# One layer of a hybrid encoder on eight cores: a projection tile moved between the last experts, own rows picked on TensorE, indexer keys stacked, more tiles outside the ring

## The diff under test

1. The last tiles. `ple_proj`'s first 128 rows are a tile of their own ahead of the gate tiles, in the ring; TensorE multiplies it just before the last pick. The second 128 rows are loaded in two column halves of 512 KB, the last two loads, and used after the gate in two halves, each in a bank of its own (0 and 5). The final product of each half waits for its half alone. The gate's tiles 0 to 7 are in the ring, 8 to 15 beside it. The late loads wait for VectorE's 31st pick where they waited for TensorE's 30th.
2. TensorE makes 12 products of 128 x 128 into a spare bank before the last pick, 3 after it and 2 before the gate. ScalarE runs a one-column sigmoid before the gate is done.
3. The own rows are no longer loaded (256 KB); TensorE picks them from the token tiles with a 0/1 matrix (32 KB more of constants). Their sum of squares, norm and transposes move behind the transposes of x and into the first key head.
4. The indexer keys' weights lie as [high 64 | low 64], so one product with x_hi and one with x_lo give both parts in 128 rows; VectorE adds the two halves. It was four products of 64 rows for each chunk.
5. Query tiles 9, 10 and 11 are loaded beside the ring.

```diff
-EARLY = 9
+EARLY = 8
+WARM = 12
+TILES += [("proj", 0)]
 TILES += [("gate", k) for k in range(KC)]
-TILES += [("proj", k) for k in range(2)]
+TILES += [("proj", k) for k in (1, 2)]
-LATE = [("gate", k) for k in range(EARLY, KC)] + [("proj", 0), ("proj", 1)]
+LATE = [("gate", k) for k in range(EARLY, KC)] + [("proj", 1), ("proj", 2)]
+IN_FREED = [("query", k) for k in (9, 10, 11)]
+BESIDE = IN_YT + IN_STAGE + IN_LATER + IN_FREED + LATE
...
-            load("xq", H[:, :], d["xq"])
...
+                if (kind, k) == IN_FREED[0]:
+                    sp.wait_ge(tile_used, used(("v", 15)))
                 if (kind, k) == LATE[0]:
+                    sp.wait_ge(u_used, LATE_FROM + 1)
+                if (kind, k) == LATE[2]:
                     sp.wait_ge(v_used, LATE_FROM)
-                if (kind, k) == LATE[-1]:
+                if (kind, k) == LATE[-2]:
                     sp.wait_ge(v_used, LATE_FROM + 1)
...
+            nc.scalar.activation(SIGWARM, ONES, ACT.Sigmoid)
...
-            dve.wait_ge(tile_used, used(("proj", 1)))
             for j in range(2):
+                dve.wait_ge(tile_used, used(("proj", j + 1)))
                 dve.wait_ge(sig_ready, j + 1)
-                seq(nc.vector.tensor_tensor(SIG[:, HALF[j]], SIG[:, HALF[j]], ps[0][:, HALF[j]], ALU.mult))
+                seq(nc.vector.tensor_tensor(SIG[:, HALF[j]], SIG[:, HALF[j]], ps[PROJBANK[j]][:, 0:BW // 2], ALU.mult))
...
+            for b in range(B4):
+                for kt in range(TT):
+                    ins = mm(blocks(7, b), OWN[:, kt, :], XTOK[:, kt, BW * b:BW * (b + 1)], start=kt == 0, stop=kt == TT - 1)
+            ins.then_inc(own_mm, 1)
...
-                    pe.wait_ge(hi_ready, first + u + 1)
-                    for k, c in chunks:
-                        mm(dst, WH[:, u, c], XH[:, k, :], start=k == 0, stop=False)
-                        mm(dst, WH[:, u, c], XL[:, k, :], start=False, stop=False)
                     pe.wait_ge(lo_ready, first + u + 1)
-                    for k, c in chunks:
-                        mm(dst, WL[:, u, c], XL[:, k, :], start=False, stop=False)
-                        ins = mm(dst, WL[:, u, c], XH[:, k, :], start=False, stop=k == KC - 1)
+                    for i in range(4):
+                        k, w = 4 * u + i, WH[:, u, 2 * IDIM * i:2 * IDIM * (i + 1)]
+                        mm(dst, w, XH[:, k, :], start=k == 0, stop=False)
+                        ins = mm(dst, w, XL[:, k, :], start=False, stop=k == KC - 1)
...
+            def project_half(w, k, j):
+                for b in range(B4):
+                    ins = mm(blocks(PROJBANK[j], b, BW // 2), PLET[:, k, :], w[:, BW // 2 * b:BW // 2 * (b + 1)], start=k == 0, stop=k == 1)
+                return ins
+
+            def keep_awake(n):
+                for _ in range(n):
+                    mm(ps[WARMBANK][:, 0:P], IDENT, IDENT, start=True, stop=True)
+
             for g in range(PICKS):
+                if g == PICKS - 1:
+                    first = tile("proj", 0)
+                    project_half(first[:, 0:D // 2], 0, 0)
+                    project_half(first[:, D // 2:D], 0, 1).then_inc(tile_used, 1)
+                    keep_awake(WARM)
...
+            keep_awake(3)
             pe.wait_ge(h3_ready, 1)
...
             sum_squares(1)
+            keep_awake(2)
...
-            for k in range(2):
-                project(tile("proj", k), PLET[:, k, :], 0, k == 0, k == 1).then_inc(tile_used, 1)
+            for j in range(2):
+                project_half(tile("proj", 1 + j), 1, j).then_inc(tile_used, 1)
```

More of the change, by code:

```diff
@@ L105 @@
 IN_LATER = [("v", 14), ("v", 11), ("v", 15), ("out", 8), ("out", 9), ("out", 10)]
-BESIDE = IN_YT + IN_STAGE + IN_LATER + LATE
+IN_FREED = [("query", k) for k in (9, 10, 11)]
+BESIDE = IN_YT + IN_STAGE + IN_LATER + IN_FREED + LATE
 IN_RING = [tile for tile in TILES if tile not in BESIDE]
@@ L113 @@
 for _name, _w in (("ident", P), ("sum4", P), ("fold", Q), ("freq", 1), ("ifreq", 1),
-                  ("rank", PK), ("ones", 1), ("mhalf", 1)):
+                  ("rank", PK), ("ones", 1), ("mhalf", 1), ("own", TT * Q)):
     CONST_COLS[_name] = slice(_at, _at + _w)
@@ L173, in layer_kernel @@
     IDENT, ONES, SUM4, FOLD = (const(n) for n in ("ident", "ones", "sum4", "fold"))
-    RANK = const("rank")
+    RANK, OWN = const("rank"), const("own").rearrange("p (k q) -> p k q", k=TT)
     MHALF = const("mhalf")
@@ L188, in pick_slot @@
         return n % SLOTS
-    areas = [cut(ytreg, j * D, D) for j in range(2)] + [cut(stage, 2 * D, D)] + [cut(later, j * D, D) for j in range(6)]
+    areas = [cut(ytreg, j * D, D) for j in range(2)] + [cut(stage, 2 * D, D)] + [cut(later, j * D, D) for j in (0, 1, 2, 3, 4, 5, 0, 1, 2)]
     areas += [cut(ytreg, j * D, D) for j in range(2)]
-    areas += [PICKED[pick_slot(LATE_FROM - 3 + j // 2)][:, j % 2 * D:(j % 2 + 1) * D] for j in range(len(LATE) - 2)]
+    freed = [PICKED[pick_slot(LATE_FROM - 3 + j // 2)][:, j % 2 * D:(j % 2 + 1) * D] for j in range(len(LATE) - 3)]
+    areas += freed[:-1] + [freed[-1][:, j * D // 2:(j + 1) * D // 2] for j in range(2)]
     AREA = dict(zip(BESIDE, areas))
@@ L209, in split_tile, with split_part @@
         return ("ki", 0) if h == INDEX_KEYS else ("k", h)
-    def split_width(h):
-        return KC * IDIM // PARTS if h == INDEX_KEYS else PW
+    def split_part(h, u):
+        n = KC * IDIM // PARTS if h == INDEX_KEYS else PW
+        w = ring[:, RING_POS[split_tile(h)] % RING, n * u:n * (u + 1)]
+        if h == INDEX_KEYS:
+            both = WH[:, u, :].rearrange("p (i e c) -> p i e c", i=4, e=2)
+            return w.rearrange("p (i c) -> p i c", i=4), both[:, :, 0, :], both[:, :, 1, :]
+        return w, WH[:, u, :], WL[:, u, :]
     ANG = cut(ytreg, 0, NTAB)
@@ L254, in layer_kernel @@
     GSUM = SMALL[:, 32:34]
+    SIGWARM = SMALL[:, 43:44]
     EPSX = SMALL[:, 22:24]
@@ L273, in layer_kernel @@
     PEERBANK = 4
+    PROJBANK = (0, 5)
+    WARMBANK = 6
     tile_loaded = [sem(f"tile_loaded{s}") for s in range(RING)]
@@ L280, in layer_kernel @@
     xg_ready, xh_ready, xl_ready = sem("xg_ready"), sem("xh_ready"), [sem(f"xl_ready{kt}") for kt in range(TT)]
-    names = ("const gains xq xtok0 xtok1 pos adm bias gainf subk ple".split())
+    names = ("const gains xtok0 xtok1 pos adm bias gainf subk ple".split())
     loaded = {n: sem("loaded_" + n) for n in names}
-    ssq_ready, ssx_ready, sumq_mm = sem("ssq_ready"), sem("ssx_ready"), sem("sumq_mm")
+    own_mm, own_ready, ssq_ready, ssx_ready, sumq_mm = sem("own_mm"), sem("own_ready"), sem("ssq_ready"), sem("ssx_ready"), sem("sumq_mm")
     own_normed, own_tr, hnq_ready = sem("own_normed"), sem("own_tr"), sem("hnq_ready")
@@ L353, in _ @@
                     sp.wait_ge(part_used, PARTS * len(SPLIT))
+                if (kind, k) == IN_FREED[0]:
+                    sp.wait_ge(tile_used, used(("v", 15)))
                 if (kind, k) == LATE[0]:
+                    sp.wait_ge(u_used, LATE_FROM + 1)
+                if (kind, k) == LATE[2]:
                     sp.wait_ge(v_used, LATE_FROM)
-                if (kind, k) == LATE[-1]:
+                if (kind, k) == LATE[-2]:
                     sp.wait_ge(v_used, LATE_FROM + 1)
                 if (kind, k) in BESIDE:
-                    sp.dma_start(AREA[kind, k], d["w_" + kind][k]).then_inc(beside_loaded[kind, k], 16)
+                    src = d["w_proj"][1][:, (k - 1) * D // 2:k * D // 2] if kind == "proj" else d["w_" + kind][k]
+                    sp.dma_start(AREA[kind, k], src).then_inc(beside_loaded[kind, k], 16)
                     continue
@@ L389, in _ @@
             pool.wait_ge(loaded["const"], 16)
-            inv_sqrt(RSTDQ, VARQ, (varq_ready, 1), rstdq_ready)
             for f in range(4):
@@ L402, in _ @@
                     pool.wait_ge(hi_ready, PARTS * TURN[h] + u + 1)
-                    n = split_width(h)
-                    w = ring[:, RING_POS[split_tile(h)] % RING, n * u:n * (u + 1)]
-                    nc.gpsimd.tensor_tensor(WL[:, u, 0:n], w, WH[:, u, 0:n].bitcast(F32), ALU.subtract).then_inc(lo_ready, 1)
+                    w, high, low = split_part(h, u)
+                    nc.gpsimd.tensor_tensor(low, w, high.bitcast(F32), ALU.subtract).then_inc(lo_ready, 1)
                 if h == 0:
+                    inv_sqrt(RSTDQ, VARQ, (varq_ready, 1), rstdq_ready)
                     inv_sqrt(RSTDX, VARX, (varx_ready, 1), rstdx_ready)
@@ L429, in high_parts @@
             def high_parts(h):
-                n, wide = RING_POS[split_tile(h)], split_width(h)
+                n = RING_POS[split_tile(h)]
                 act.wait_ge(tile_loaded[n % RING], 16 * (n // RING + 1))
@@ L435, in high_parts @@
                         act.wait_ge(part_used, PARTS * (TURN[h] - 1) + u + 1)
-                    nc.scalar.activation(WH[:, u, 0:wide], ring[:, n % RING, wide * u:wide * (u + 1)], ACT.Copy).then_inc(hi_ready, 1)
-            act.wait_ge(loaded["xq"], 16)
```

(74 more changed lines are left out.)

## The computation

```python
hn = rms_norm(h, norm_mix)
qa, ka, va, qb, kb, vb, qi, ki, wi = split(hn @ w_in)
out_a = chunked_relpos_attention(rms(qa), rms(ka), va, rel_bias)      # 8 heads
# the indexer (16 query heads of 64, one key head of 64) picks the 64 best keys of each query
out_b = dsa_attention(rope(rms(qb)), rope(rms(kb)), vb, rope(qi), rope(ki), wi)   # 8 heads
h = h + concat([out_a, out_b]) @ w_out
h = h + peer_ffn(rms_norm(h, norm_ffn))      # 8 heads x 16 experts of each token, gathered u and v rows
gate = sigmoid(rms_norm(h, norm_ple) @ ple_gate)
h = h + gate * (p @ ple_proj)                # p: 256 wide, so ple_proj is 2 tiles of 128 x 2048
```

## Baseline

| | us |
|---|---|
| median of 3 runs | 555.26 (555.26 to 556.84) |
| the profiled execution's own time | 555.66 |
| its span, slowest core (others 548.0 to 552.2) | 554.1 |
| PE busy | 336.7 (61%) |
| DVE busy | 187.4 (34%) |
| POOL busy | 150.6 (27%) |
| ACT busy | 93.0 (17%) |
| share of DMA in the chain that ended last | 51% |
| share of PE in it | 34% |
| moved by DMA | 182.76 MB, 329 GB/s of reads over the span |

### Its profile

The page is one execution under the profiler, slowest core; times in us unless marked ns, Lnnn a source line. Parts: engine busy times, 40 slices in busy tenths (PEclk is TensorE's granted clock), DMA queues, the critical chain, the costliest instruction groups (busy, mean ns, idle before and its releaser), DMA issues.

```text
span 554.1 us, 7184 instructions; the slowest of 8 cores (548.0 to 554.1 us)
## 1 busy us (share of the span) xinstructions
PE 336.7 (61%) x2620; PEld 199.7 (36%) x2620; DVE 187.4 (34%) x337; ACT 93.0 (17%) x217; POOL 150.6 (27%) x117
## 2 busy tenths in 40 slices
PE   2899998899999998966555003322232233323387
PEld 2778767785898875812002000000000000000031
DVE  0910521341252863100000763335433443443311
ACT  2532325342242312100011001000000000000001
POOL 0883665642154630000000121133221221320000
PEclk9799999998999999986575555555555555555567
DMA  8999999999979999999999999999999999999994
GB/s 221 355 337 342 335 343 310 337 335 349 343 229 334 339 344 341 346 326 329 342 345 343 343 348 335 315 344 341 338 344 338 348 350 344 344 347 345 334 342 163
DMA packets 21604, 182.76 MB, mean 330 GB/s; under 512 B 2673, under 2 KB 3217, under 8 KB 3649
## 3 DMA queue, kind: packets, MB, share of 16 engines
q1 hardware_dynamic: 16674, 115.01, 61.4%
q0 software_dynamic: 4608, 67.11, 35.3%
q10 hardware_dynamic: 288, 0.18, 0.2%
HBM read 182.03 MB, written 0.26 MB: 329 GB/s over the span
## 4 chain that ended last, share of the span: by engine, by line
DMA 51%; PE 34%; DVE 6%; issue 4%; ACT 2%; POOL 1%; SPq 0%; ACTq 0%; DVEq 0%; POOLq 0%
DMA later<-in_uv,expert_index 30%; DMA ring<-in_w_query 10%; DMA ring<-in_w_k 9%; PE bank L900 6%; PE bank L1017 6%; PE bank L962 4%; PE bank L966 4%; PE bank L963 4%; DVE later L864 3%; PE bank L1044 3%; PE bank L1181 2%; DMA gains<-in_gains 2%; PE bank L932 1%; PE bank L922 1%; POOL w_lo L405 1%
## 5 line engine op out<-in xcount | busy, mean ns | idle before, releaser
L405 POOL TENSOR_TENSOR w_lo<-ring,w_hi 128x512 fp32r<-128x512 f32 (+1 forms) x68 | 90.3, 1350 | 76.5 <-ACT w_hi L436 75.7
L1181 PE MATMUL bank<-later,work 128*32 128x512 f32 x160 | 38.7, 1057 | 112.7 <-DVE work L867 112.7
L900 PE MATMUL bank<-ring,own_t 128*32 128x512 f32 x416 | 62.9, 726 | 20.8 <-DMA ring<-in_w_query 15.2
L382 POOL DMA_INDIRECT later<-in_uv,expert_index x20 | 29.7, 1487 | 158.5 <-PE bank L1181 93.6
L962 PE MATMUL bank<-x_hi,w_hi 128*128 128x256 f32 x256 | 68.0, 296 | 6.1 <-ACT w_hi L436 6.1
L864 DVE SCALAR_TENSOR_TENSOR later<-later,work 128x2048 f32<-128x2048 f32 x20 | 45.9, 2296 | 63.0 <-DMA later<-in_uv,expert_index 63.0
L963 PE MATMUL bank<-x_lo,w_hi 128*128 128x256 f32 x256 | 66.4, 290 | 0.0
L1181 PEld LDWEIGHTS bank<-later,work 128*32 128x32 f32 x160 | 4.6, 140 | 145.4 <-issue 145.4
L962 PEld LDWEIGHTS bank<-x_hi,w_hi 128*128 128x128 f32 x256 | 51.1, 200 | 9.1 <-issue 9.1
L1181 PE MATMUL bank<-stage,work 128*32 128x512 f32 x96 | 23.2, 1057 | 49.6 <-DVE work L867 49.6
L436 ACT ACTIVATE w_hi<-ring 128x512 fp32r<-128x512 f32 (+1 forms) x68 | 38.9, 612 | 86.3 <-DMA ring<-in_w_k 55.4
(11 more groups left out here) (196 smaller groups left out, 332.9 us busy)
## 6 DMA issues: line engine op xcount, KB each, us to landing
ring<-in_w_k SPq DMA_DIRECT2D x16, 1024.0 KB, 24.6
ring<-in_w_q SPq DMA_DIRECT2D x16, 1024.0 KB, 24.2
ring<-in_w_query SPq DMA_DIRECT2D x16, 1024.0 KB, 29.0
ring<-in_w_v SPq DMA_DIRECT2D x12, 1024.0 KB, 22.4
ring<-in_w_out SPq DMA_DIRECT2D x11, 1024.0 KB, 19.3
ring<-in_w_gate SPq DMA_DIRECT2D x9, 1024.0 KB, 28.6
ring<-in_w_idx SPq DMA_DIRECT2D x8, 1040.0 KB, 27.0
later<-in_w_v SPq DMA_DIRECT2D x3, 1024.0 KB, 17.0
```

What stands on the lines that cost most here:

```text
L382: nc.gpsimd.indirect_dma_start(PICKED[pick_slot(n)], None, d["uv"], bass.IndirectOffsetOnAxis(ap=IDX[:, n:n + 1], axis=0)).then_inc(picked ...
L405: nc.gpsimd.tensor_tensor(WL[:, u, 0:n], w, WH[:, u, 0:n].bitcast(F32), ALU.subtract).then_inc(lo_ready, 1)
L900: ins = mm(blocks(bank, b), lhsT, w[:, BW * b:BW * (b + 1)], start=first, stop=last)
L1181: ins = mm(blocks(PEERBANK, b), DG[:, g, :], PICKED[pick_slot(g)][:, D + BW * b:D + BW * (b + 1)], start=g == 0, stop=g == PICKS - 1)
```

## On the chip

The edit hardly moved the run time (-0.41%).

The changed kernel took 553.62 us (median of 6 runs, 552.97 to 555.18), the kernel before 555.99 us beside it (6 runs, 555.26 to 556.86). The ratio is 0.9959, with a 95% interval of 0.9942 to 0.9976: about 2.3 us faster where 8.5 us had been forecast. The profiled execution took 554.48 us, its span 552.9 us on the slowest core (546.9 to 552.9 on the eight). In some executions one die (cores 0 to 3 or 4 to 7), or both, had a mean granted clock of about 0.70 and ran some 8 us longer, so the text also gives a "mean core span", the mean over the cores of all dies whose four cores had a mean clock above 0.72, with its standard error.

What follows compares the result with a forecast made beforehand. The prediction took the DMA stream, about 340 GB/s with 182.76 MB to move, to bound the kernel. Its terms summed as 555.3 - 0.7 - 3.3 - 4.3 - 0.2, about 546.8 us, range 543 to 551.

Steps and rivals of the forecast that it cites:

- the tail: From the gate to the kernel's end: the last half tile's landing decides, ending at 549.8, 4.3 us less than 554.1.
- The hole at 154 to 160 us: DMA stream at 135 GB/s while TensorE does the indexer keys; stacking them to 32 products was to save 3.3 us.
- The 0.7 us for 0.23 MB fewer bytes: Whole DMA stream: 0.23 MB less to move in all, 0.7 us at 340 GB/s.
- The 0.2 us for where those tiles go: Query tiles beside the ring and own rows off the head: counted as 0.2 us, since the stream is full there.
- the chain of work through the gate reaches 549.3 us: Kernel's tail: the chain follows TensorE through the gate from 530.12 and reaches 549.3, 3 us behind the loads.
- The 546.2: Kernel's tail: at 193 GB/s over 542 to 549.5, the late loads were taken to end near 546.2 us.

## Afterwards

### Why the prediction was wrong

It had the direction and the limit right (the DMA stream sets the time; bytes and holes in it count), but forecast 8.5 us, and 2.3 came. The main cause of the miss is the tail, the work from the last expert on: it was priced at 4.3 us and was worth nothing measurable. The hole at 154 to 160 us was priced at 3.3 us and was worth about 1. Term by term:

The 0.7 us for 0.23 MB fewer bytes fits. With the own rows not loaded and three query tiles loaded beside the ring, and nothing else, the mean core span (the mean time of a core where the metric is the slowest core's) fell by 0.7 us (standard error 0.35). The 0.2 us for where those tiles go is too small to be seen.

The 3.3 us for the hole failed by its size. The step took a stall of TensorE at the indexer keys, in which the slowest core moved 135 GB/s for 6 us, and priced it as if every core lost its 3.6 us. The eight cores moved 278 GB/s on average, and beside a core at 135 or 173 the core next to it moved 362 or 367. With the stacked keys alone TensorE was 4.8 us earlier at the next products, the hole shrank to 324 GB/s, and the kernel took 0.9981 of the time (0.9963 to 0.9999), 1.05 us less. The Trainium skill's page "HBM Reference", section Specifications (TRN2), has two cores share one stack's bandwidth, 358 GB/s each when both stream; cores 4 and 5 at 367 and 173, and 6 and 7 at 135 and 362, agree with it in that a core may have more than its usual 340 while its neighbour stands.

The 4.3 us for the tail failed: the tail's changes alone, with everything ahead of them as before, gave a ratio of 1.0001 (0.9986 to 1.0016). Two steps of the term were wrong.

First, it said that the chain of work through the gate reaches 549.3 us, 3 us behind the end of the loads at 546.2, so that much could be taken out of TensorE and the tail before the loads would decide. The 546.2 came from the mean rate over 542 to 549.5 as if the loads ran at full rate and then stopped. On that core, the slowest of the kernel before, the stream tapers instead:

```profile
545.00:546.00 1.00, 1.00 (x12) 0.31 (x8) 0.00 (x0) 0.00 (x0) 0.00 (x0) 0.81 0.64 262
546.00:547.00 1.00, 1.00 (x12) 0.31 (x8) 0.00 (x0) 0.00 (x0) 0.00 (x0) 0.81 0.18 74
547.00:548.00 1.00, 1.00 (x12) 0.31 (x8) 0.00 (x0) 0.00 (x0) 0.00 (x0) 0.81 0.02 8
```

(Stretch in us, length, busy time and instructions of five engines, granted clock, DMA share, GB/s.) The last bytes come after 547, and TensorE takes up its last tile at 548.75: about 1 us of slack, not 3. On core 4 of the same execution TensorE already waited for that tile:

```profile
540.00:542.00 2.00, 1.53 (x16) 0.29 (x8) 0.00 (x0) 1.16 (x1) 0.00 (x0) 1.00 0.35 143
542.00:544.00 2.00, 1.06 (x8) 0.19 (x8) 0.00 (x0) 0.96 (x3) 0.00 (x0) 1.00 0.01 4
```

```profile
542.80 1.06 PE L900 MATMUL bank<-later,ple_t 128*32 128x512 f32 x8 [1.27 <-DMA later<-in_w_proj]
```

The first fence is its stretches, the second its timeline (start, length, and in brackets the idle time before and what ended it): reckoned by the mean rate the bytes stop at about 540.8, but the tile is there at 542.8. With the indexer keys stacked and nothing else changed, so with the old tail, seven of the eight cores waited for the last projection tile, for 0.38 to 0.92 us. This is its slowest core:

```profile
545.14 1.06 PE L906 MATMUL bank<-later,ple_t 128*32 128x512 f32 x8 [0.89 <-DMA later<-in_w_proj]
```

So TensorE had at most about 1 us to give before it met the loads. Taking out the spare products that wake TensorE ahead of the gate, in the changed kernel with the late loads requested as before, showed the same from the other side: 551.62 us for 550.84, ratios of 0.9957 and 0.9953. Half the clock at the gate's start cost nothing that could be measured.

Second, the term kept the loads' end where it was, although the diff moves their request from TensorE's 30th pick to VectorE's 31st. With one gather left in flight the stream ran nearly empty: 86 GB/s over 516 to 518 on the slowest core. The mean over the cores was 287, 299 and 307 GB/s over 510 to 516, 516 to 519 and 522 to 526, where it was 330, 333 and 351 before. The last gather came sooner for it, 192.3 us behind the first for 194.1. But the 9 MB that end the kernel came later, and TensorE waited for three gate tiles: the gate took 21.8 us for 19.2. With the request put back alone, the hole was gone and the gate took 19.3 us.

What that hole costs in the end is supported, not proved. With the request put back the kernel took 0.9953 of the time of the kernel before, and the changed kernel 0.9959 in its own measurement, which is no difference. Side by side on one chip the two had 0.9980 (0.9931 to 1.0029) and 1.0021 (0.9975 to 1.0068), and mean core spans 0.63 us apart (standard error 0.3). With the tail's changes alone, putting the request back took the gain in mean core span from 0.24 us (standard error 0.2) to 0.95 (0.3), on two chips. All point the same way, to some 0.6 us; none is far from its error. On the Trainium skill's page "DMA: Bandwidth & Descriptors", section Queues, rings and completion order, each DMA engine takes turns between the queues that have work for it; the trace agrees, as the gathers end 2.1 us later (194.4 for 192.3) when the late loads are in the other queue beside them.

The sum of what was measured apart, by mean core spans: keys 0.6, own rows and query tiles 0.7, tail 0.2, together 1.5 us (standard error 0.4); the changed kernel had 1.4 and 1.2 us on the two chips where that mean was taken beside the kernel before. So what it gained is mostly the first two. The 2.3 us is the metric's figure, of the slowest core; on those two chips the metric gave 1.0019 and 1.0021, with wide intervals (0.9950 to 1.0089 and 0.9975 to 1.0068), so the gain by that measure rests on the first measurement. The tail's saved TensorE time (a tile less, a full clock at the gate's start, no table load behind the gate) is real in the trace and was worth 0.2 us by the mean core span.

What stays open: why the changed kernel's profiled execution was granted only 0.81 to 0.92 of the clock over 154 to 160 us, where the kernel before and the one with stacked keys alone had 1.00. There its hole was 288 GB/s, hardly better than 278, and TensorE reached the products behind the indexer keys at 161.4 us. With the late loads requested early, with and without the spare products, the same code at a clock of 1.00 moved 332 and 322 GB/s and reached them at 159.4 and 159.5. So in that execution part of the keys' gain was missing along with the clock.

### What to carry to other kernels

Where a stream of loads sets the end, follow the last load from its request on. Compute saved behind it is worth only the distance to that load's landing, and not to the point that a mean rate gives: here 1 us and not 3. Ask too what moving its request does to the stream. Read a hole in the stream on every core before you price it; the slowest core's is not the kernel's. Delaying loads to speed up the ones ahead of them only reordered the bytes here, and left a hole, as nothing else was queued.

### What the runs showed of the hardware

The stream did not stop at once at its end: on core 4 of the kernel before it moved 238 GB/s over 540 to 541 us, 49 in the next microsecond and 8 in the one after, and TensorE could use the last 1 MB tile at 542.8, about 2 us behind the 540.8 that the mean rate gives. Ten loads on one queue took 7.7 us to issue in the changed kernel (516.24 to 523.93, about 0.8 us each).

Keeping TensorE busy ahead of the gate raised the granted clock to 1.00 over 522 to 530 us on all eight cores of the changed kernel, where seven of the eight had 0.50 over all of it before. It was not always kept: in the changed kernel's profiled execution all eight cores then showed 0.81 from about 532 us. The spare products are not shown to be the reason. The kernel before, which has none, showed 0.81 on six cores from 538 to 542 us on, and with the tail's changes alone, spare products included, all eight cores stayed at 1.00 until about 538.
